# A decoder layer on eight cores: a new order of the first two chunks, one DVE step moved, one TensorE wait split

**Profile.** How to read it: one execution, slowest core, us unless ns; L and a number is a source line. 1 busy time by engine, 2 the same in 40 slices (tenths; PEclk the granted TensorE clock), 3 DMA queues, 4 the chain that set the end, 5 groups by cost and what they waited for, 6 DMA issues and landing times.

```text
span 1778.7 us, 29776 instructions; the slowest of 8 cores (1772.1 to 1778.7 us)
## 1 busy us (share of the span) xinstructions
PE 1648.9 (93%) x9280; PEld 796.3 (45%) x9280; DVE 915.3 (51%) x1767; ACT 976.3 (55%) x1466; POOL 360.2 (20%) x457
## 2 busy tenths in 40 slices
PE   3899999999979999999999999979999999999998
PEld 1455555555544444445444433433444444444443
DVE  2677767777657647647556613883112121121276
ACT  4545454454468898898889899762121111121354
POOL 2445555555451000000000100001020010100222
PEclk9999999999989999999999999999999999999999
DMA  9744434434220000000000293468220020212654
GB/s 275 202 108 119 119 100 122 113 110 119 36 36 1 1 1 1 1 1 1 1 1 1 34 174 67 176 245 174 58 84 12 36 83 1 83 36 58 169 175 144
DMA packets 39798, 145.85 MB, mean 82 GB/s; under 512 B 4192, under 2 KB 4576, under 8 KB 36448
## 3 DMA queue, kind: packets, MB, share of 16 engines
q1 hardware_dynamic: 28800, 102.99, 16.8%
q0 software_dynamic: 10848, 40.97, 13.8%
HBM read 156.59 MB, written 28.31 MB: 104 GB/s over the span
## 4 chain that ended last, share of the span: by engine, by line
PE 70%; DVE 10%; ACT 8%; issue 6%; DMA 3%; POOL 2%; DVEq 0%; ACTq 0%; SPq 0%; POOLq 0%
PE ps L284 13%; PE ps L1047 10%; PE ps L1409 9%; PE ps L1385 9%; PE ps L1387 8%; PE ps L1034 6%; PE ps L1032 5%; ACT arena L1077 5%; PE ps L1422 3%; DMA arena<-w_in 2%; DVE arena L600 2%; PE ps L973 1%; PE ps L969 1%; DVE arena L571 1%; POOL arena L771 1%
## 5 line engine op out<-in xcount | busy, mean ns | idle before, releaser
L1077 ACT ACTIVATE arena<-ps 128x1024 bf16<-128x1024 f32 (+1 forms) x576 | 533.3, 974 | 70.9 <-PE ps L1032 38.8
L284 PE MATMUL ps<-arena 128*128 128x512 bf16 (+2 forms) x1920 | 387.1, 354 | 34.1 <-ACT arena L426 29.9
L1047 PE MATMUL ps<-arena 128*128 128x512 bf16 (+3 forms) x1280 | 332.8, 350 | 13.6 <-DVE arena L1162 13.4
L284 PEld LDWEIGHTS ps<-arena 128*128 128x128 bf16 x1920 | 181.7, 97 | 190.0 <-issue 44.0
L1471 ACT ACTIVATE arena<-ps 128x512 f32<-128x512 f32 x88 | 52.5, 597 | 243.8 <-PE ps L1387 243.8
L1555 DVE TENSOR_TENSOR arena<-arena,ps 128x512 bf16<-128x512 f32 x88 | 60.4, 688 | 239.2 <-ACT arena L1471 239.0
L1047 PEld LDWEIGHTS ps<-arena 128*128 128x128 bf16 x1280 | 117.0, 97 | 140.6 <-issue 33.8
L1032 PE MATMUL ps<-arena 96*128 96x512 bf16 (+3 forms) x640 | 167.5, 352 | 9.9 <-ACT arena L1077 4.5
L1385 PE MATMUL ps<-arena 128*128 128x512 bf16 x704 | 170.2, 384 | 3.9 <-DVE arena L1555 3.9
L1034 PE MATMUL ps<-arena 128*128 128x512 bf16 (+3 forms) x640 | 164.1, 346 | 7.1 <-ACT arena L1077 4.9
L1387 PE MATMUL ps<-arena 128*128 128x512 bf16 x704 | 168.3, 380 | 0.0
(11 more groups left out here) (201 smaller groups left out, 2131.4 us busy)
## 6 DMA issues: line engine op xcount, KB each, us to landing
arena<-x_all SPq DMA_DIRECT2D x80, 512.0 KB, 3.4
arena<-xt_all POOLq DMA_DIRECT2D x16, 1024.0 KB, 9.8
hs<-arena SPq DMA_DIRECT2D x32, 512.0 KB, 3.3
arena<-hs SPq DMA_DIRECT2D x32, 512.0 KB, 4.6
arena<-w_in SPq DMA_DIRECT2D x8, 1024.0 KB, 15.7
out<-arena SPq DMA_DIRECT2D x16, 512.0 KB, 3.0
arena<-w_gate POOLq DMA_DIRECT2D x8, 704.0 KB, 25.3
arena<-w_up POOLq DMA_DIRECT2D x8, 704.0 KB, 30.6
```

What stands on the lines that cost most here:

```text
L284: ins = e.matmul(pbank(c, pos)[:, 0:ncol], lhsT=XT[c % 2][:, kc, slot * 128:(slot + 1) * 128], rhs=w_in3[:, kc, c0:c0 + ncol], start=(kc = ...
L1047: ins = e.matmul(ACC[run(t) % 2][:, 512 - w:512], lhsT=VV[:, blk, 64 * a:64 * a + 128], rhs=pr[:, j, :], start=(first(t) and j == 0), stop ...
L1077: e.activation(out=prob_view(t), in_=score_view(t), func=AF.Exp).then_inc(a_ex, 1)
```

**Old kernel.**

| what | us |
|---|---|
| median of the runs | 1780.6 |
| the profiled execution's own time | 1780.37 |
| its span (slowest core, core 4) | 1778.7 |
| TensorE busy | 1648.9 (93% of the span) |
| DVE busy | 915.3 (51%) |
| ACT busy | 976.3 (55%) |
| POOL busy | 360.2 (20%) |
| first matmul of the projection starts | 21.36 |
| first matmul of chunk 1 starts | 63.26 |
| load of one chunk's xt_all, issue to landing, median | 9.8 |

**Task.**

```python
def token_mixer(xn, positions, w_in, ...):
    proj = xn @ w_in                       # rq, rk, rv, rg (512 each), cq 384, ckv 256, kr 32
    rq = rope(rq.reshape(shp), positions)
    rk = rope(rk.reshape(shp), positions) * (RET_HEAD_DIM ** -0.5)
    ry = retention_chunkwise(rq, rk, rv.reshape(shp))
    ret_out = jax.nn.silu(rg) * head_groupnorm(ry, ret_gn_w)
    qh = rmsnorm(cq, mla_q_norm) @ w_uq
    kvh = rmsnorm(ckv, mla_kv_norm) @ w_ukv
    ...
    mla_out = mla_causal(q, k, v)
    return jnp.concatenate([ret_out, mla_out], axis=-1) @ w_o

def reference(x, p, positions, ...):
    h = x
    mix = token_mixer(rmsnorm(h, pre_mix_norm), positions, ...)
    h = h + rmsnorm(mix, post_mix_norm)
    hn = rmsnorm(h, pre_ffn_norm)
    ff = (jax.nn.silu(hn @ w_gate) * (hn @ w_up)) @ w_down
    h = h + rmsnorm(ff, post_ffn_norm)
    e = rmsnorm(p @ w_ple_proj, ple_norm)
    return h + e * jax.nn.sigmoid(h @ w_ple_gate + b_ple_gate)
```

**Change tried.** Weight groups are reordered: keys, values, latents, query latent, queries, gates. Chunk 0 is computed group by group: all four keys, all four values, the four latents with the states, then position 14. Its queries and gates (12, 13) are computed within chunk 1, whose own order is keys, latents, values. The x of chunk 1 (xt_all) is issued when the first half of the third group has landed, ahead of the last weight groups in time; its four x_all blocks go ahead of the last two groups. The x of chunk 2 is issued when chunk 0's position 13 is done. Staging of weights goes to six buffers, and block 3 of chunk 0 has key and value buffers of its own. From chunk 2 on the order of TensorE and ACT is as before; DVE computes `probabilities` directly after `latent_norm`. In stage 3 the one wait ahead of the down projection becomes three within it.

```diff
-W_GROUPS = [(512, 512), (1024, 512), (2432, 288), (0, 512), (1536, 512), (2048, 384)]
+W_GROUPS = [(512, 512), (1024, 512), (2432, 288), (2048, 384), (0, 512), (1536, 512)]
...
+    KEYS, VALS, LATS = (0, 3, 6, 9), (1, 4, 7, 10), (2, 5, 8, 11)
+    outs = [(0, p) for p in KEYS + VALS + LATS + (14,)]
+    outs += [(1, p) for p in KEYS + LATS + VALS] + [(0, 12), (0, 13), (1, 12), (1, 13), (1, 14)]
+    outs += [(c, p) for c in range(2, NCH) for p in range(15)]
...
@@ sp_stage1
-            if j == 2:
+            if j == 4:
                 for n in range(4):
                     e.dma_start(out=XS0[n], in_=x_all[n * 128:(n + 1) * 128, :]).then_inc(d_x0[n], 16)
-            if j == 11:
+            if j == 8:
                 for n in range(4, 6):
-                    e.dma_start(out=XS[n - 4], in_=x_all[n * 128:(n + 1) * 128, :]).then_inc(d_x[n - 4], 16)
+                    e.dma_start(out=XS[n % 2], in_=x_all[n * 128:(n + 1) * 128, :]).then_inc(d_x[n % 2], 16)
+                for n in range(6, 8):
+                    e.wait_ge(a_st, n - 3)
+                    e.dma_start(out=XS0[n - 4], in_=x_all[n * 128:(n + 1) * 128, :]).then_inc(d_x0[n - 4], 16)
...
@@ pe_stage1
-        for c in range(NCH):
+        e.wait_ge(d_xt[0], 16)
+        for pos in KEYS + VALS:
+            output(0, pos)
+        for s in range(4):
+            output(0, LATS[s])
+            states(0, s)
+        output(0, 14)
+        e.wait_ge(d_xt[1], 16)
+        for pos in KEYS:
+            output(1, pos)
+        output(1, LATS[0])
+        output(1, LATS[1])
+        turn_ck(0)
+        output(1, LATS[2])
+        output(1, LATS[3])
+        turn_kc(0)
+        output(1, VALS[0])
+        for s in range(3):
+            output(1, VALS[s + 1])
+            states(1, s)
+        output(0, 12)
+        output(0, 13)
+        states(1, 3)
+        turn_qk(0)
+        output(1, 12)
+        scores(0)
+        output(1, 13)
+        output(1, 14)
+        outputs_y(0)
+        for c in range(2, NCH):
...
@@ dve_stage1, from chunk 2 on
+        for c in range(2, NCH):
             turn_products(c, 0)
-            if c >= 1:
-                latent_arg(c - 1)
+            latent_arg(c - 1)
             values(c, 0)
-            if c >= 1:
-                latent_norm(c - 1)
-                key_rope(c - 1)
+            latent_norm(c - 1)
+            probabilities(c - 1)
+            key_rope(c - 1)
             turn_products(c, 1)
-            if c >= 1:
-                probabilities(c - 1)
             values(c, 1)
...
@@ pool_stage1
         angles(0)
+        angles(1)
+        for i in range(4):
+            turned(0, i)
+        e.wait_ge(d_w0[4], 16)
+        e.dma_start(out=XT[1], in_=xt_all[1]).then_inc(d_xt[1], 16)
...
+        turned(0, 4)
+        e.wait_ge(p_o, out_no[0, 13] + 1)
+        e.dma_start(out=XT[0], in_=xt_all[2]).then_inc(d_xt[0], 16)
...
@@ pe_stage3
-            e.wait_ge(v_act, (q + 1) * NFC)
...
                     for fc in range(NFC):
+                        if b == 0 and half == 0 and fc in (0, NFC - 2, NFC - 1):
+                            e.wait_ge(v_act, q * NFC + max(fc + 1, NFC - 2))
                         ins = e.matmul(banks[4 + 2 * (b % 2) + half], lhsT=ACTT[fc][:, own(b)], rhs=WD2[fc // 2][:, fc % 2, c], start=(fc == 0), stop=(fc == NFC - 1))
```

More of the change, by code:

```diff
@@ L201, in build_program @@
     posf = pos_i.bitcast(F32)
+    KH3_0 = A.bf(512)
+    VA3_0 = A.bf(512)
     w_ukv_sb = at_bf(o_xt0, 2 * 1024)
@@ L209, in build_program @@
     wstage = ckvnT.bitcast(F32)
-    WST = [wstage[:, i * 2048:(i + 1) * 2048] for i in range(4)] + [cqnT.bitcast(F32)[:, 0:2048]]
+    rstage = retT.bitcast(F32)
+    WST = ([rstage[:, 0:2048], rstage[:, 2048:4096]] + [wstage[:, o:o + 2048] for o in (512, 4608)]
+           + [wstage[:, o:o + 1152] for o in (2560, 6656)])
+    w_buf = (0, 1, 2, 3, 4, 5, 0, 1, 2, 3, 0, 1)
+    w_use = [w_buf[:j + 1].count(w_buf[j]) for j in range(12)]
     xstage = KT_A.bitcast(F32)
@@ L216, in build_program @@
     d_misc, d_pos = sem("d_misc"), sem("d_pos")
-    d_w0 = [sem("d_w0_%d" % i) for i in range(5)]
+    d_w0 = [sem("d_w0_%d" % i) for i in range(6)]
     d_x0 = [sem("d_x0_%d" % i) for i in range(4)]
@@ L232, in build_program, with keys_of, vals_of, x_landed @@
     UA, UP, YB = banks[5], banks[6], banks[7]
-    def pbank(c, pos):
-        return banks[(15 * c + pos) % 4]
-    def xs_tile(n):
-        return XS0[n] if n < 4 else XS[(n - 4) % 2]
+    KEYS, VALS, LATS = (0, 3, 6, 9), (1, 4, 7, 10), (2, 5, 8, 11)
+    outs = [(0, p) for p in KEYS + VALS + LATS + (14,)]
+    outs += [(1, p) for p in KEYS + LATS + VALS] + [(0, 12), (0, 13), (1, 12), (1, 13), (1, 14)]
+    outs += [(c, p) for c in range(2, NCH) for p in range(15)]
+    out_no = {cp: i for i, cp in enumerate(outs)}
+    turn_of = {cp: i for i, cp in enumerate([(c, p // 3) for c, p in outs if p % 3 == 0])}
+    def pbank(c, pos):
+        return banks[out_no[c, pos] % 4]
+    def keys_of(c, s):
+        return KH3_0 if (c, s) == (0, 3) else KH[s]
+    def vals_of(c, s):
+        return VA3_0 if (c, s) == (0, 3) else VA[s]
+    def xs_tile(n):
+        return XS0[n] if n < 4 else (XS0[n - 4] if n in (6, 7) else XS[n % 2])
+    def x_landed(e, n):
+        if n < 4:
+            e.wait_ge(d_x0[n], 16)
+        elif n in (6, 7):
+            e.wait_ge(d_x0[n - 4], 32)
+        elif n < 6:
+            e.wait_ge(d_x[n % 2], 16)
+        else:
+            e.wait_ge(d_x[n % 2], 16 * (n // 2 - 2))
     def sp_stage1(e):
@@ L244, in sp_stage1 @@
             g, half = j // 2, j % 2
-            if j == 2:
+            if j == 4:
                 for n in range(4):
                     e.dma_start(out=XS0[n], in_=x_all[n * 128:(n + 1) * 128, :]).then_inc(d_x0[n], 16)
-            if j == 11:
+            if j == 8:
                 for n in range(4, 6):
-                    e.dma_start(out=XS[n - 4], in_=x_all[n * 128:(n + 1) * 128, :]).then_inc(d_x[n - 4], 16)
-            if j >= 5:
-                e.wait_ge(a_w, 2 * (j - 4))
-                e.wait_ge(v_w, 2 * (j - 4))
+                    e.dma_start(out=XS[n % 2], in_=x_all[n * 128:(n + 1) * 128, :]).then_inc(d_x[n % 2], 16)
+                for n in range(6, 8):
+                    e.wait_ge(a_st, n - 3)
+                    e.dma_start(out=XS0[n - 4], in_=x_all[n * 128:(n + 1) * 128, :]).then_inc(d_x0[n - 4], 16)
+            if j >= 6:
+                was = w_buf[:j][::-1].index(w_buf[j]) + 1
+                e.wait_ge(a_w, 2 * (j - was + 1))
+                e.wait_ge(v_w, 2 * (j - was + 1))
             m = 4 * WG[g][1]
[L255 to L258, removed]
+            e.dma_start(out=WST[w_buf[j]][:, 0:m], in_=w_in[:, w_off[g] + half * m:w_off[g] + (half + 1) * m]).then_inc(d_w0[w_buf[j]], 16)
+        for n in range(8, NBLK):
+            e.wait_ge(a_st, n - 3 if n < 10 else n - 1)
+            e.dma_start(out=XS[n % 2], in_=x_all[n * 128:(n + 1) * 128, :]).then_inc(d_x[n % 2], 16)
     def pe_stage1(e):
@@ L264, in freed @@
             if pos in (0, 3, 6, 9, 12):
-                e.wait_ge(v_rp, 5 * c + pos // 3 + 1)
+                e.wait_ge(v_rp, turn_of[c, pos // 3] + 1)
             elif pos in (1, 4, 7, 10):
@@ L273, in output @@
         def output(c, pos):
-            g = pos % 3 if pos < 12 else pos - 9
+            g = pos % 3 if pos < 12 else (4, 5, 3)[pos - 12]
             slot = pos // 3 if pos < 12 else 3
@@ L278, in output @@
                 e.wait_ge(v_w, 4 * (g + 1))
-            i = 15 * c + pos
+            i = out_no[c, pos]
             if i >= 4:
-                freed((i - 4) // 15, (i - 4) % 15)
+                freed(*outs[i - 4])
             c0, ncol = WG[g]
@@ L288, in states @@
         def states(c, s):
-            e.wait_ge(g_k, 5 * c + s + 1)
+            e.wait_ge(g_k, turn_of[c, s] + 1)
             e.wait_ge(v_va, 4 * c + s + 1)
@@ L294, in states @@
                 hs_ = slice(h * 128, (h + 1) * 128)
-                ins = e.matmul(UA[:, hs_], lhsT=KH[s][:, hs_], rhs=VA[s][:, hs_], start=(s == 0 and h == 0), stop=(s == 3), skip_group_check=True)
+                ins = e.matmul(UA[:, hs_], lhsT=keys_of(c, s)[:, hs_], rhs=vals_of(c, s)[:, hs_], start=(s == 0 and h == 0), stop=(s == 3), skip_group_check=True)
             if s < 3:
@@ L305, in turn_qk @@
         def turn_qk(c):
-            e.wait_ge(g_k, 5 * c + 5)
+            e.wait_ge(g_k, turn_of[c, 4] + 1)
             if c >= 1:
                 e.wait_ge(a_rt, c)
+            else:
+                e.wait_ge(a_kc, 1)
             for h in range(4):
@@ L324, in turn_ck @@
             e.wait_ge(v_cn, c + 1)
-            e.wait_ge(a_qk, c + 1)
+            if c >= 1:
+                e.wait_ge(a_qk, c + 1)
             for k in range(2):
@@ L335, in outputs_y @@
                 hs_ = slice(h * 128, (h + 1) * 128)
-                e.matmul(YB[:, hs_], lhsT=PT[:, hs_], rhs=VA[3][:, hs_], start=True, stop=False)
```

(185 more changed lines are left out.)

7 lines of the change are left out of this document (1 added, 6 removed).

**Outcome.** Run time went down by 1.4%.

The changed kernel takes 1755.6 us (1754.8 to 1756.2, four executions), the kernel before 1780.6 us in the same runs: ratio 0.9858, 95% interval 0.9842 to 0.9873, so 1.4% faster.

What follows compares the result with a forecast made beforehand. TensorE was taken as the bound, except in the opening, which waits for data. Gains of 20 + 7 + 10 = 37 us, less a little for new short waits, took 1780.6 to 1743.6; predicted 1744 us, range 1735 to 1757.

Steps and rivals of the forecast that it cites:

- moving the masked scores forward on DVE: DVE, chunks 2 to 15: masked scores directly behind the latent scaling end TensorE's output-step waits, 14 x 1.45 = 20 us.
- the split wait ahead of the down projection: Down projection: its first product no longer waits for the last gated block, so nearly all of 7.1 us goes.
- the opening: First chunks: keys and values run while later weights land, most of 14 us idle goes; gain estimated at 10 us.
- a gain of over 2%: Whole kernel: faster by over 2%, below 1745.0 us, chance 0.55; within 2% 0.41; slower 0.04.
- a new short wait: Chunks in the new DVE order: the latent copy must wait 0.7 us longer for the key rotation.
- about 14 us of waits: Opening behind its first 21.4 us: 8.5 us for converted weights, 4.0 for the second chunk's x, one 1.6 us output wait.
- 3 to 4 us for chunk 2's x: Opening: chunk 2's x loads only after chunk 0's late gate output, leaving about 3 to 4 us of new idle.
- TensorE would stay warmer: Opening: with most of the idle time gone TensorE also stays warmer; no separate size given.

**Why the prediction was right in direction and 12 us too low.**

The kernel became 25.3 us faster, from 1780.9 to 1755.6 us; forecast were 1744 us in a range of 1735 to 1757. The forecast was a sum of three gains: 20 us from moving the masked scores forward on DVE, 7 us from the split wait ahead of the down projection, 10 us from the new order of the first two chunks (the opening). The direction and the first two terms held, and the third came out at nothing. The time lies inside the range by 1.4 us, which is owed to the width of the range, and a gain of over 2%, held the likeliest, did not come.

- **Main cause of the gain: one DVE step moved.** The masked scores were ready but stood on DVE behind the key rotation and the next rotary products, so that TensorE idled 1.45 us in each of 15 chunks. Put directly behind the latent scaling in all of them, alone and in the kernel before, they gave 1780.9 - 1762.1 = 18.8 us. In the change itself 14 chunks follow the new order, which makes 14 x 1.45 = 20 us, as forecast, less 2.6 us of a new short wait that was named beforehand and not subtracted: the latent copy waits for a key rotation that ends later, 0.2 to 0.3 us at a time. A chunk went from 27.95 to 26.68 us.
- **The down projection's wait.** Its first 20 products need only gated blocks that are long ready; the wait for the last block, 1.8 us in each of four quarters, went. Alone it gave 6.3 us where 7 were forecast, with no new wait.
- **The step that failed: the opening, forecast at 10 us.** With the new opening alone the kernel took 1781.2 us against 1780.9, nothing. The forecast let about 14 us of waits go and put one in their place, 3 to 4 us for chunk 2's x. Three things were otherwise. First, the old waits shrank and did not vanish: on core 4 those for weights (behind the first, which was to stay) and for chunk 1's x went from 12.5 us to 5.4 us, 1.7 us for the fourth weight group, 1.4 us for conversions of weights on DVE and 2.3 us for the x. Chunk 1 began there at 49.6 us and not at 63.3, but 3.6 us of that is work of chunk 0 that was only put off. Second, 3.2 us of new short waits, 2.0 for the products of the key rotation, 0.7 for rotated queries and 0.5 for the latents, were put at nothing. With 6.0 us for chunk 2's x that makes 14.6 us on core 4, as long as the 14.5 us before; in the mean of the eight cores the two sums were 13.3 and 14.4 us. The wait for chunk 2's x itself was 4.3 us in that mean, near its forecast, and 2.6 to 6.0 us by core. Third, chunk 2 lost what was left. In the mean of the cores TensorE was 1.5 us early at the query transposes of chunk 1, but then took 29.4 us for chunk 2 and not 26.7 as for the later ones, and was back at the old time (124.9 us against 125.1). A wait of 1.4 to 2.2 us for chunk 2's first rotated keys from POOL stood there on every core.
- **The clock.** The forecast added that TensorE would stay warmer. On core 1 it was at its full 2.4 GHz (granted clock 1.00 from 80 to 90 us), then idle for 5.33 us, and from 90 to 100 us the granted clock was 0.66: the next eight matmuls took 3.57 us against 1.89, which is the level of 1.2 GHz. That cost stood in no term of the sum. With chunk 2's x in a buffer of its own and the chain behind it shortened, the wait at this place was 1.1 us and the granted clock stayed at 1.00 on seven of eight cores (0.83 on the eighth). The Trainium skill (TensorE: Matmul & The Clock Gate, Part 1: The HAM clock gate) says that the unthrottled clock is what activity releases, not the default state; the two stretches agree with that. Over the opening as a whole (20 to 98 us, mean of the cores) the granted clock was 0.92 before and 0.95 after, but 0.96 in the kernel with only the DVE step moved, which has the old opening, so no run shows the new opening warmer or colder.
- **Removing the longest new wait would not have given the gain either.** With chunk 2's x loaded 13 us earlier (67.4 against 80.8 us) into a buffer of its own the kernel took 1755.5 us, unchanged: 4.0 us of idle appeared at the transposes of chunk 0's retention result, whose chain over DVE and POOL takes 5.7 us and ends, on core 1 of the changed kernel, at the moment at which x lands (92.55 and 92.51 us). Before the change 10.6 us of TensorE's time lay between the start of that chain and the transposes; the new order left one output of 1.9 us there. Shortening that chain alone left 1755.5 us too. Both together took 1750.2 us. So about 5 of the 10 us forecast were held by this pair of waits, each hidden by the other. The rest stays in the other waits, which were not taken apart one by one; why chunk 2's first keys come late is open too.

**What to carry to other kernels.**

When an engine waits for a step whose input has long been ready, look at what stands ahead of it in the in-order queue of the engine that makes it; one moved line gave about 70% of this whole change. A reordered opening should be costed by a list of what each step in the new order needs and when that is there, not by the waits of the old order that it removes. And when one long wait is taken away and the time stays, look at the instruction right behind it: here two chains ended together and hid each other, and only both together showed their price.

**What the runs showed of the hardware.**

The same load of x for chunk 2 (1 MB written) took different times on the eight cores of one execution. In the changed kernel it was issued between 77.6 and 80.8 us, and the matmul that waited for it started 9.0 us later on core 7 and 92.88 - 80.51 = 12.4 us later on core 4, where a load of this kind took 9.8 us in the median of the kernel before. In each of the pairs of cores 0 and 1, 2 and 3, 4 and 5, 6 and 7 the core that issued its load first had the shorter one: 9.0 to 9.9 us against 11.7 to 12.4. The same held in all four pairs in the kernel with the new opening alone (8.7 to 10.1 us against 10.7 to 11.9) and in the changed kernel with the retention chain shortened (9.0 to 9.5 against 11.3 to 12.0); for chunk 1's x in the kernel before, beside which weights were still loading, it held in three of four pairs. What the two cores of a pair share no run here isolates. Cores 1 and 4, whose loads were issued last (80.8 and 80.5 us) and ended last (92.5 and 92.9 us), were also those with the longest spans of the changed kernel's profiled execution (1754.6 and 1754.4 us). With chunk 2's x loaded earlier into its own buffer and the chain shortened, the cores' query transposes of chunk 2 lay between 119.2 and 122.9 us, not between 121.1 and 127.5 as in the changed kernel.
